# A hybrid decoder step: x in four column pieces, one bias product for the far pages, bias rows on 128 partitions, another order of the first loads

## The chip, the core and the metric

One core of a Trainium2 chip runs the whole program. The metric is the device time of one execution in microseconds; the times of before come from three runs. The core has five engines with a queue each: TensorE (PE, with weight loads listed as PEld), VectorE (DVE), ScalarE (ACT), GpSimd (POOL) and SyncE (SP). SP and ACT issue the DMA transfers.

## What is computed

One layer of a decoder: 256 prompt positions and 8 single-token samples with a cache of 2,048 positions each (16 pages of 128). The input projection `z = x @ w_in` (2048 x 8192) gives queries, keys, values, the input u of a state-space scan and gates. What the change touches is the start of this and the bias of the attention scores:

```
bias = transpose(rel_bias[rel_bucket(q_pos, k_pos)], (2, 0, 1))      # 32 buckets x 8 heads
s = where(causal, q @ k * HEAD_DIM ** -0.5 + bias, NEG_INF)          # two maps per head
p = softmax(s);  p_diff = p[map 0] - lam * p[map 1];  out = p_diff @ v
```

The bucket depends on the distance of query and key alone; from a certain distance (at most 128) on it is the last one. The scan's coefficients come from ssm_a_re, ssm_a_im and ssm_log_dt (32 rows of 128, below "the scan rows"). After the attention and the scan follow projections, a layer norm, a gated feed-forward part with a short convolution, and a second layer norm.

## The kernel before, in words

Each engine has its program in one block (`sync`, `gpsimd`, `tensor`, `scalar`, `vector`), and semaphores order them; the order of all work is written out by hand. The transposed x (16 tiles of 128 x 264: 256 prompt columns and 8 samples) stays in SBUF as the moving operand. Each output tile of the projection (`z_tile`, line 673) is 16 products of a 128x128 weight tile, f32, into one of two PSUM banks; ACT copies it out (`evict`, line 1109). The weights of one tile are 1 MB and lie in a ring of four slots. The order of tiles is `SLOT_ORDER` (line 113): q0 to q7, u0, k0 to k3, u1, k4 to k7, v0, and then a long loop over heads in which v, u and gate tiles alternate with attention, scan and the cache pages. A tile may start when the tile two before it has been evicted (`z_read`) and its weights are in (`ring_in`). The first four weights are issued by SP (`load_weights(sp, 0..3)`); the weights of tile n + 4 are issued by ACT behind the eviction of tile n (line 1130).

SP's queue at the start (lines 357 to 398): x_prompt, x_sample, three loads of scan rows, weights 0 and 1, the bucket table, rel_bias, page table, weight 2, the scan's c, b and state rows, small parameters, weight 3, a copy of state_conv to an output, the Toeplitz rows, and then keys of the cache (line 433 on), which wait for the page numbers, the setup copies and free buffers.

PE at the start (lines 651 to 743): for each of 16 tiles three transposes of x (two of 128 rows, one of the 8 samples), in four PSUM banks in turn; q0; the bias products (below); q1; q2; transposes of the state and c rows; q3; seven transposes of scan parameters; q4; q5; transposes of the padded b rows; then q6, q7, u0, the query rows of the samples, k0 and so on.

ACT at the start (lines 1096 to 1107): it first waits for the scan rows and works on them (Exp, Exp, Sin, Sin, in turn with DVE), and only then copies the 16 transposed tiles of x out of the banks. Between evictions it computes the scan's `turns` and `rotation` tables (line 1146 on, behind `evict(("q", 5))` and `evict(("q", 6))`), for which POOL makes `fractions` (line 589). POOL also multiplies the cache's keys with the broadcast queries (`products`, line 597), DVE reduces them.

The bias: a table with one-hot columns (33 rows: 32 buckets and one for "masked") comes from DRAM. A product of it with rel_bias gives the Toeplitz rows of the 8 heads (line 702, 8 output rows), the bias of the 16 pages (lines 703 to 705, one product for each) and of the new keys (lines 707 to 709, one for each sample, the mask among its columns). Each of these f32 products stands as two instructions in the profile. SP stores the Toeplitz rows to DRAM 128 times per head (`scratch`, line 395) and reads them back skewed, with a row pitch of 383 in place of 384 (line 397), so that each partition gets its own shift.

Of the kernel before, what the change touches and what calls it, by code (L numbers as in the profile page):

```python
# [13 lines left out]
ALU = mybir.AluOpType  # L14
# [6 lines left out]
P = 128  # L21
D = 2048
T = 256
B = 8
# [28 lines left out]
OH_TOEP, OH_PAGE, OH_NEW = 0, 384, 384 + PAGES * P  # L53
OH_COLS = OH_NEW + B * P


def bucket_table():

    def bucket(n):
        n = np.maximum(n, 0)  # L60
        large = 16 + (np.log(np.maximum(n, 1).astype(np.float32) / np.float32(16)) / np.float32(np.log(8.0))
                      * np.float32(16)).astype(np.int32)
        return np.where(n < 16, n, np.minimum(large, NB - 1))

# [8 lines left out]
    k = np.arange(PAGES * P)  # L73
    mark(OH_PAGE + k, PAGES * P - k)
    for b in range(B):
        r = np.arange(P)
        mark(OH_NEW + b * P + r, np.where(r == b, 0, -1))
    return table
# [57 lines left out]
def build(nc, a, out, scratch):  # L136
    with ExitStack() as ctx:
# [83 lines left out]
        table = k_pages[0:NB + 1, 0:OH_COLS]  # L221
# [64 lines left out]
        xs_in, tab_in, par_in, lam_in, st_in = sems("x_in", "table_in", "params_in", "lambda_in", "state_in")  # L286
# [9 lines left out]
        lam_exp, acc_zero = sems("lambda_exp", "pv_sums_zeroed")  # L296
# [46 lines left out]
        def _(sp):  # L343
# [13 lines left out]
            sp.dma_start(x_rows[:, 0:2, :], a["x_prompt"][0].rearrange("(c p) d -> p c d", p=P)).then_inc(xs_in, 16)  # L357
            sp.dma_start(x_rows[0:B, 2, :], a["x_sample"].rearrange("b o d -> (b o) d")).then_inc(xs_in, 16)
            for n, name in enumerate(("ssm_a_re", "ssm_a_im")):
                sp.dma_start(s5_rows[0:PAIRS, n * P:(n + 1) * P],  # L360
                             a[name][0].rearrange("(q g) s -> q (g s)", g=2)).then_inc(rows_in, 16)
            sp.dma_start(small[0:PAIRS, 0:2],
                         a["ssm_log_dt"].rearrange("o (q g) -> (o q) g", g=2)).then_inc(rows_in, 16)
            load_weights(sp, 0)
            load_weights(sp, 1)
            sp.dma_start(table, a["buckets"]).then_inc(tab_in, 16)
            sp.wait_ge(rel_ready, 1)
            sp.dma_start(small[0:NB, 32:32 + H], a["rel_bias"]).then_inc(tab_in, 16)
            sp.dma_start(page_no[0:1, :], a["page_table"].rearrange("(o b) g -> o (b g)", o=1)).then_inc(page_in, 16)
            load_weights(sp, 2)  # L370
# [16 lines left out]
            with nc.allow_non_contiguous_dma("one column each"):  # L387
                sp.dma_start(small[:, 16:24], a["ssm_d"].rearrange("o (t p) -> p (o t)", p=P)).then_inc(lam_in, 16)
                sp.dma_start(small[:, 24:25], a["subln_g"].rearrange("o p -> p o")).then_inc(lam_in, 16)
            load_weights(sp, 3)  # L390

            sp.dma_start(out["conv_sample"][0, :, 0, :], a["state_conv"][0, :, 1, :]).then_inc(out_stored, 16)

            sp.wait_ge(tr_used, KT + 1)
            sp.dma_start(scratch, toep_rows[0:H, :].unsqueeze(1).to_broadcast([H, P, 384])).then_inc(toep_out, 16)
            sp.wait_ge(toep_out, 16)
            sp.dma_start(bias.rearrange("p (h x) -> p h x", h=H),
                         bass.AP(scratch.tensor, P - 1, [[383, P], [384 * P, H], [1, 256]])).then_inc(toep_in, 16)
# [38 lines left out]
            sp.wait_ge(toep_in, 16)  # L437
# [9 lines left out]
            for p in range(4):  # L447
                load_keys(1, p)
            for i in range(H - 1):
# [121 lines left out]
        def _(pool):  # L571
# [34 lines left out]

            fractions(0)
# [38 lines left out]
        def _(pe):  # L646
# [5 lines left out]
            pe.wait_ge(xs_in, 32)  # L652
            for k in range(KT):
                wait(pe, tr_used, k - 3)
                for c in range(2):
                    transpose(bank[k % 4][:, c * P:(c + 1) * P], x_rows[:, c, k * P:(k + 1) * P])
                transpose(bank[k % 4][:, T:N], x_rows[0:B, 2, k * P:(k + 1) * P]).then_inc(tr, 1)
# [42 lines left out]
            pe.wait_ge(tab_in, 32)  # L700
            rel = small[0:NB + 1, 32:32 + H]
            pe.matmul(bank[4][0:H, 0:384], rel, table[:, OH_TOEP:OH_TOEP + 384], start=True, stop=True).then_inc(tr, 1)
            for p in range(PAGES):
                last = pe.matmul(bank[5][:, p * H:(p + 1) * H], table[:, OH_PAGE + p * P:OH_PAGE + (p + 1) * P],
                                 rel, start=True, stop=True)
            last.then_inc(tr, 1)
            for b in range(B):
# [19 lines left out]
            z_tile(("q", 3))  # L727
# [5 lines left out]
            z_tile(("q", 4))  # L733
            z_tile(("q", 5))
            pe.wait_ge(s5_dve, 4)
# [98 lines left out]
            z_tile(("q", 6))  # L834
# [251 lines left out]
        def _(act):  # L1086
# [124 lines left out]
            def copy_sums(b):  # L1211
# [255 lines left out]
        def _(dve):  # L1467
# [254 lines left out]
            dve.wait_ge(toep_in, 16)  # L1722
# [282 lines left out]
```

## Time and profile before

| what | value |
|---|---|
| time, three runs | 1795.48 us median (1793.28 to 1809.72) |
| the profiled execution: time | 1793.65 us |
| the profiled execution: span on the core | 1791.8 us |
| mean granted clock of TensorE | 0.974 |
| PE busy | 1705.2 us, 95% of the span |
| DVE, ACT, POOL busy | 62%, 37%, 23% |
| DMA | 393.5 MB, mean 220 GB/s |

The span runs from the first to the last instruction on the core; the time has 1.85 us around it. PE's share is a mean over stages. Clock 1.00 stands for 2.4 GHz, 0.5 for 1.2 GHz, and values between are means over a stretch. L681 is the product in `z_tile`, L649 the helper for transposes, L1090 ACT's helper for copies.

### The profile page before, as it was taken

The numbers are of one execution on the slowest core, as the hardware profiler recorded it, in microseconds if no ns is written. First come the engines' busy times: TensorE is split into PE (matmuls) and PEld (weight loads), VectorE is DVE, ScalarE is ACT, GpSimd is POOL, SyncE is SP. The second block draws the span as 40 slices with busy tenths as digits, with TensorE's granted clock in tenths as the row PEclk, the third lists the DMA queues.
The fourth block names the chain that finished last, engine by engine and source line by source line (L and its number), as shares of the span: only waits on it lengthen the run. The fifth ranks groups of instructions, "written<-read, shape, count | busy, mean of one in ns | idle before, by whom it ended". The sixth has DMA issues, their size and how long they took to land.

```text
span 1791.8 us, 32340 instructions
## 1 busy us (share of the span) xinstructions
PE 1705.2 (95%) x11806; PEld 1479.0 (83%) x11806; DVE 1102.4 (62%) x1728; ACT 660.9 (37%) x1000; POOL 411.3 (23%) x357
## 2 busy tenths in 40 slices
PE   7899999999999999589997899999999999999996
PEld 5786766666666666389997799999999999999995
DVE  1245678768767663266767467776776776555555
ACT  2021234434433412133343644444445444333333
POOL 1034776766776750000001300000000000000001
PEclk9999999999999999799999799999999999999998
DMA  9776899999999986566665366667766765866651
GB/s 213 167 204 213 288 366 349 362 365 345 365 363 338 359 306 187 177 164 172 181 189 141 94 180 170 170 170 181 188 177 176 188 165 138 213 186 174 184 167 49
DMA packets 556485, 393.51 MB, mean 220 GB/s; under 512 B 25722, under 2 KB 504847, under 8 KB 556079
## 3 DMA queue, kind: packets, MB, share of 16 engines
q1 hardware_dynamic: 424224, 325.07, 60.5%
q10 hardware_dynamic: 132160, 67.11, 13.4%
q8 instruction: 61, 1.00, 0.2%
q14 instruction: 40, 0.33, 0.0%
HBM read 385.47 MB, written 7.02 MB: 219 GB/s over the span
## 4 chain that ended last, share of the span: by engine, by line
PE 90%; DMA 3%; DVE 2%; SPq 2%; ACT 2%; POOL 1%; issue 0%; ACTq 0%; DVEq 0%
PE bank L681 26%; PE bank L999 17%; PE bank L994 17%; PE bank L993 17%; PE bank L669 4%; PE bank L649 2%; DMA weight_ring<-in_w_in 2%; PE bank L764 1%; PE bank L753 1%; SPq L478 1%; PE bank L779 1%; POOL h_lo L641 1%; ACT work L1090 0%; DMA small<-in_ssm_log_dt 0%; DMA work<-in_cache_k 0%
## 5 line engine op out<-in xcount | busy, mean ns | idle before, releaser
L681 PE MATMUL bank<-work,weight_ring 128*128 128x264 f32 x2176 | 535.6, 398 | 7.4 <-DMA weight_ring<-in_w_in 6.9
L681 PEld LDWEIGHTS bank<-work,weight_ring 128*128 128x128 f32 x2176 | 407.8, 193 | 122.6 <-issue 56.9
L1364 ACT ACTIVATE weights_hi<-weight_ring 128x2048 fp32r<-128x2048 f32 (+1 forms) x166 | 309.7, 1866 | 517.6 <-PE bank L994 396.9
L1825 DVE TENSOR_TENSOR weights_lo<-weight_ring,weights_hi 128x2048 fp32r<-128x2048 f32 (+1 forms) x166 | 369.6, 2227 | 114.6 <-ACT weights_hi L1364 65.8
L993 PE MATMUL bank<-h_hi,weights_hi 128*128 128x264 f32 x1376 | 345.9, 289 | 16.1 <-POOL h_lo L641 16.0
L604 POOL TENSOR_TENSOR work<-work 128x512 f32<-128x512 f32 x256 | 319.5, 1278 | 110.4 <-DMA work<-in_cache_k 87.8
L994 PE MATMUL bank<-h_lo,weights_hi 128*128 128x264 f32 x1376 | 341.2, 286 | 0.0
L993 PEld LDWEIGHTS bank<-h_hi,weights_hi 128*128 128x128 f32 x1376 | 261.2, 190 | 21.1 <-issue 10.8
L994 PEld LDWEIGHTS bank<-h_lo,weights_hi 128*128 128x128 f32 x1376 | 261.6, 190 | 0.0
L634 POOL TENSOR_TENSOR work<-work,ffn_scratch 128x1056 f32<-128x1056 f32 x4 | 12.1, 3038 | 1080.5 <-DVE ffn_scratch L1893 1080.5
L1662 DVE TENSOR_REDUCE work<-work 128x8 f32<-128x512 f32 x256 | 163.3, 676 | 42.5 <-POOL work L604 42.4
L999 PE MATMUL bank<-h_hi,weights_lo 128*128 128x264 f32 x1376 | 182.4, 285 | 0.0
L999 PEld LDWEIGHTS bank<-h_hi,weights_lo 128*128 128x128 f32 x1376 | 174.1, 190 | 0.0
L993 PE MATMUL bank<-hidden_hi,weights_hi 128*128 128x264 f32 x688 | 169.7, 284 | 1.8 <-DVE ffn_scratch L1935 1.8
L994 PE MATMUL bank<-hidden_lo,weights_hi 128*128 128x264 f32 x688 | 169.3, 284 | 0.0
L1932 DVE SCALAR_TENSOR_TENSOR ffn_scratch<-bank,conv_and_ln_parameters,ffn_scratch 128x255 f32<-128x255 f32 x86 | 41.5, 483 | 149.0 <-ACT ffn_scratch L1090 148.9
L993 PEld LDWEIGHTS bank<-hidden_hi,weights_hi 128*128 128x128 f32 x688 | 129.5, 188 | 2.1 <-DVE ffn_scratch L1935 2.0
L994 PEld LDWEIGHTS bank<-hidden_lo,weights_hi 128*128 128x128 f32 x688 | 129.4, 188 | 0.0
L1090 ACT ACTIVATE work<-bank 128x264 f32<-128x264 f32 (+9 forms) x128 | 44.2, 363 | 219.5 <-PE bank L681 95.6
L669 PE MATMUL bank<-work 128*16 128x256 f32 x1024 | 80.5, 386 | 22.3 <-DMA work<-in_cache_v 22.3
L999 PE MATMUL bank<-hidden_hi,weights_lo 128*128 128x264 f32 x688 | 91.4, 284 | 0.0
L999 PEld LDWEIGHTS bank<-hidden_hi,weights_lo 128*128 128x128 f32 x688 | 86.7, 188 | 0.0
(255 smaller groups left out, 1895.1 us busy)
## 6 DMA issues: line engine op xcount, KB each, us to landing
weight_ring<-in_w_up SPq DMA_DIRECT2D x86, 1024.0 KB, 5.7
work<-in_cache_k SPq DMA_DIRECT2D x256, 256.0 KB, 6.6
work<-in_cache_v SPq DMA_DIRECT2D x128, 512.0 KB, 6.5
weight_ring<-in_w_in ACTq DMA_DIRECT2D x60, 1024.0 KB, 12.8
weight_ring<-in_w_down SPq DMA_DIRECT2D x32, 1024.0 KB, 5.8
weight_ring<-in_w_out SPq DMA_DIRECT2D x16, 1024.0 KB, 5.8
weight_ring<-in_w_down SPq DMA_DIRECT2D x16, 704.0 KB, 4.7
weight_ring<-in_w_proj_attn SPq DMA_DIRECT2D x16, 512.0 KB, 4.0
```

The costliest lines, as they stand in the source:

```text
L604: pool.tensor_tensor(half_page(2 * n + e), half_page(2 * n + e), q_b[b % 2][:, e * 512:(e + 1) * 512], ALU.mult).then_inc(kq_ready, 1)
L649: return pe.transpose(dst, src, ident[0:k, 0:k])
L669: last = pe.matmul(bank[5][32 * g:32 * g + 16, 0:2 * P], score[b % 3][:, p * 16:(p + 1) * 16], page(v_pages, n)[:, g * 2 * P:(g + 1) * 2 * ...
L681: last = pe.matmul(bank[n % 2][:, 0:N], slot(n % SLOTS, k), tiles[k], start=(k == 0), stop=(k == len(tiles) - 1))
L993: pe.matmul(dst[:, 0:N], weight(w_hi, off, k0 + k), highs[k], start=start and k == 0, stop=False)
L994: last = pe.matmul(dst[:, 0:N], weight(w_hi, off, k0 + k), lows[k], start=False, stop=False)
L999: last = pe.matmul(dst[:, 0:N], weight(w_lo, off, k0 + k), highs[k], start=False, stop=stop and k == len(highs) - 1)
L1090: return act.activation(dst, src, ACT.Copy, scale=scale)
L1364: act.activation(w_hi[:, (j % 2) * KT * P:(j % 2) * KT * P + k_tiles * P].bitcast(F32R), slot3(j, 0, k_tiles).rearrange("p k m -> p (k m)" ...
L1662: dve.tensor_reduce(score[b % 3][:, p * 16 + 8 * e:p * 16 + 8 * e + 8], half_page(2 * n + e).rearrange("p (m d) -> p m d", d=HD), AX.X, AL ...
L1825: dve.tensor_tensor(w_lo[:, cols].bitcast(F32R), slot3(off % SLOTS, 0, k_tiles).rearrange("p k m -> p (k m)"), w_hi[:, cols], ALU.subtract ...
L1932: n1 = ch.did(dve.scalar_tensor_tensor(y[:, 1:T], ps[:, 0:T - 1], par(1), y[:, 1:T], ALU.mult, ALU.add))
```

## The change

x_sample is loaded first, then x_prompt in four pieces of 512 columns with a semaphore each, then weight 0, and only then the scan rows. The table has 768 columns instead of 3,456: one block of 128 columns for all far pages, one for the nearest page, one for the new keys. POOL spreads rel_bias to 128 columns (each head 16 times, `rel_rows`), so the Toeplitz product has 128 output rows; the mask of the new keys is put in by POOL behind ACT's copy. The Toeplitz rows are stored 32 times per head instead of 128, from 128 partitions, and read back in four pieces of 32 partitions. Weights 1, 2 and 3 come ahead of the scan's c, b and state rows, so that q3 runs before the transposes of these, q4, q5 and q6 before the next groups. The copy of state_conv moves behind the first keys of sample 1.

```diff
-OH_TOEP, OH_PAGE, OH_NEW = 0, 384, 384 + PAGES * P
-OH_COLS = OH_NEW + B * P
+OH_TOEP, OH_FAR, OH_PAGE, OH_NEW = 0, 384, 384 + P, 384 + 2 * P
+OH_COLS = OH_NEW + P
+SKEWS = 32
...
-            sp.dma_start(x_rows[:, 0:2, :], a["x_prompt"][0].rearrange("(c p) d -> p c d", p=P)).then_inc(xs_in, 16)
             sp.dma_start(x_rows[0:B, 2, :], a["x_sample"].rearrange("b o d -> (b o) d")).then_inc(xs_in, 16)
+            for j in range(4):
+                cols = slice(j * D // 4, (j + 1) * D // 4)
+                sp.dma_start(x_rows[:, 0:2, cols], a["x_prompt"][0].rearrange("(c p) d -> p c d", p=P)[:, :, cols]
+                             ).then_inc(x_in[j], 16)
+            load_weights(sp, 0)
             for n, name in enumerate(("ssm_a_re", "ssm_a_im")):
...
-            load_weights(sp, 0)
-            load_weights(sp, 1)
             sp.dma_start(table, a["buckets"]).then_inc(tab_in, 16)
             sp.wait_ge(rel_ready, 1)
             sp.dma_start(small[0:NB, 32:32 + H], a["rel_bias"]).then_inc(tab_in, 16)
+            load_weights(sp, 1)
+            load_weights(sp, 2)
             sp.dma_start(page_no[0:1, :], a["page_table"].rearrange("(o b) g -> o (b g)", o=1)).then_inc(page_in, 16)
-            load_weights(sp, 2)
+            load_weights(sp, 3)
...
-            load_weights(sp, 3)
-
-            sp.dma_start(out["conv_sample"][0, :, 0, :], a["state_conv"][0, :, 1, :]).then_inc(out_stored, 16)
 
             sp.wait_ge(tr_used, KT + 1)
-            sp.dma_start(scratch, toep_rows[0:H, :].unsqueeze(1).to_broadcast([H, P, 384])).then_inc(toep_out, 16)
+            sp.dma_start(scratch.rearrange("h p y -> (h p) y")[0:H * SKEWS].rearrange("(g e) y -> g e y", e=H * SKEWS // P),
+                         toep_rows.unsqueeze(1).to_broadcast([P, H * SKEWS // P, 384])).then_inc(toep_out, 16)
             sp.wait_ge(toep_out, 16)
-            sp.dma_start(bias.rearrange("p (h x) -> p h x", h=H),
-                         bass.AP(scratch.tensor, P - 1, [[383, P], [384 * P, H], [1, 256]])).then_inc(toep_in, 16)
+            for p in range(0, P, SKEWS):
+                sp.dma_start(bias[p:p + SKEWS].rearrange("p (h x) -> p h x", h=H),
+                             bass.AP(scratch.tensor, P - 1 - p, [[383, SKEWS], [384 * SKEWS, H], [1, 256]])
+                             ).then_inc(toep_in, 16)
...
             for p in range(4):
                 load_keys(1, p)
+            sp.dma_start(out["conv_sample"][0, :, 0, :], a["state_conv"][0, :, 1, :]).then_inc(out_stored, 16)
...
+            pool.wait_ge(tab_in, 32)
+            pool.tensor_copy(rel_rows.rearrange("p (h r) -> p h r", h=H),
+                             small[0:NB + 1, 32:32 + H].unsqueeze(2).to_broadcast([NB + 1, H, P // H])).then_inc(rel_rows_ready, 1)
+            pool.wait_ge(tr_used, KT + 3)
+            pool.affine_select(out=bias_nw, in_=bias_nw, compare_op=ALU.is_equal, fill=MASK, base=0,
+                               pattern=[[-1, B], [0, H]], channel_multiplier=1).then_inc(new_bias_ready, 1)
             fractions(0)
...
-            pe.wait_ge(xs_in, 32)
+            pe.wait_ge(xs_in, 16)
             for k in range(KT):
+                if k % 4 == 0:
+                    pe.wait_ge(x_in[k // 4], 16)
                 wait(pe, tr_used, k - 3)
...
-            pe.wait_ge(tab_in, 32)
+            pe.wait_ge(rel_rows_ready, 1)
             rel = small[0:NB + 1, 32:32 + H]
-            pe.matmul(bank[4][0:H, 0:384], rel, table[:, OH_TOEP:OH_TOEP + 384], start=True, stop=True).then_inc(tr, 1)
-            for p in range(PAGES):
-                last = pe.matmul(bank[5][:, p * H:(p + 1) * H], table[:, OH_PAGE + p * P:OH_PAGE + (p + 1) * P],
-                                 rel, start=True, stop=True)
+            pe.matmul(bank[4][:, 0:384], rel_rows, table[:, OH_TOEP:OH_TOEP + 384], start=True, stop=True).then_inc(tr, 1)
+            for n, at in enumerate((OH_FAR, OH_PAGE)):
+                last = pe.matmul(bank[5][:, n * H:(n + 1) * H], table[:, at:at + P], rel, start=True, stop=True)
             last.then_inc(tr, 1)
-            for b in range(B):
-                last = pe.matmul(bank[6][:, b * H:(b + 1) * H], table[:, OH_NEW + b * P:OH_NEW + (b + 1) * P],
-                                 rel, start=True, stop=True)
-            last.then_inc(tr, 1)
+            pe.matmul(bank[6][:, 0:H], table[:, OH_NEW:OH_NEW + P], rel, start=True, stop=True).then_inc(tr, 1)
             z_tile(("q", 1))
             z_tile(("q", 2))
+            z_tile(("q", 3))
             pe.wait_ge(tr_used, KT + 3)
...
-            setup_copy(0, toep_rows[0:H, :], bank[4][0:H, 0:384])
+            setup_copy(0, toep_rows, bank[4][:, 0:384])
             act.wait_ge(tr, KT + 2)
-            copy(bias_pg.rearrange("p (x j) -> p x j", j=2),
-                 bank[5][:, 0:PAGES * H].unsqueeze(2).to_broadcast([P, PAGES * H, 2])).then_inc(tr_used, 1)
-            setup_copy(2, bias_nw, bank[6][:, 0:B * H])
+            far, near = (bank[5][:, n * H:(n + 1) * H].unsqueeze(2).to_broadcast([P, H, 2]) for n in range(2))
+            copy(bias_pg[:, 0:(PAGES - 1) * 2 * H].rearrange("p (g h j) -> p g h j", h=H, j=2),
+                 far.unsqueeze(1).to_broadcast([P, PAGES - 1, H, 2]))
+            copy(bias_pg[:, (PAGES - 1) * 2 * H:].rearrange("p (h j) -> p h j", j=2), near).then_inc(tr_used, 1)
+            setup_copy(2, bias_nw.rearrange("p (b h) -> p b h", b=B), bank[6][:, 0:H].unsqueeze(1).to_broadcast([P, B, H]))
...
             dve.wait_ge(mail_read, MAIL["new_scores", 0] + 1)
+            dve.wait_ge(new_bias_ready, 1)
```

In the same way q4 to q7 each come one place earlier against the three groups of transposes behind q3.

## Rows read from the trace of the kernel before

**Rows 1.** The page's part 2, busy tenths in 40 slices of the whole span

```profile
PE   7899999999999999589997899999999999999996
...
PEclk9999999999999999799999799999999999999998
```

**Rows 2.** Waits of PE, 0 to 215 us: total, times, longest (us)

```profile
PE bank L681 <- DMA weight_ring<-in_w_in: 6.9, 1, 6.9
PE bank L764 <- DVE conv_and_ln_parameters L1619: 4.4, 1, 4.4
```

**Rows 3.** PE's timeline, 0 to 215 us: start, length, instructions

```profile
9.66 3.32 PE L649 MATMUL bank<-ident,work 128*128 128x128 f32 x12 [9.66 <-DMA work<-in_x_sample]
13.71 9.91 PE L649 MATMUL bank<-ident,work 128*128 128x128 f32 x36 [0.72 <-ACT work L1090]
24.10 9.62 PE L681 MATMUL bank<-work,weight_ring 128*128 128x264 f32 x32 [0.48 <-ACT work L1090]
33.65 0.81 PE L702 MATMUL bank<-work,small 33*8 33x384 f32 x2
34.39 3.74 PE L704 MATMUL bank<-small,work 33*128 33x8 f32 x32
37.98 2.75 PE L708 MATMUL bank<-small,work 33*128 33x8 f32 x16
...
57.48 2.35 PE L649 MATMUL bank<-ident,work 128*128 128x128 f32 x20
59.67 7.29 PE L681 MATMUL bank<-work,weight_ring 128*128 128x264 f32 x32
...
81.70 9.81 PE L681 MATMUL bank<-work,weight_ring 128*128 128x264 f32 x32 [6.88 <-DMA weight_ring<-in_w_in]
91.35 1.91 PE L649 MATMUL bank<-ident,work 128*128 128x128 f32 x16
```

**Rows 4.** The chain of waits, 0 to 100 us: start, length, what

```profile
2.79 7.52 DMA small<-in_ssm_log_dt
...
50.57 31.00 DMA weight_ring<-in_w_in
```

**Rows 5.** Busy time by stage; columns after POOL: granted clock, DMA share, GB/s

```profile
40.70:50.50 9.80, 9.80 (x34) 7.98 (x34) 0.00 (x0) 0.23 (x1) 0.00 (x0) 0.74 0.74 187
50.50:57.50 7.00, 7.00 (x34) 5.91 (x33) 0.00 (x0) 0.39 (x1) 0.00 (x0) 1.00 0.72 124
...
81.70:91.50 9.80, 9.80 (x34) 7.94 (x35) 0.00 (x0) 0.27 (x1) 0.00 (x0) 0.75 1.08 376
...
200.00:672.00 472.00, 468.74 (x2675) 316.64 (x2675) 346.69 (x609) 168.50 (x372) 325.57 (x276) 1.00 1.01 349
```

**Rows 6.** SP's timeline, 0 to 215 us

```profile
42.88 0.73 SPq L395 DMA_DIRECT2D toeplitz_rows<-work  x1
77.74 0.39 SPq L397 DMA_DIRECT2D work<-toeplitz_rows  x1
```

**Rows 7.** DMA: GB/s over 8 to 16 us, SP's queue over 47 to 78

```profile
GB/s 265 187 120 115 143 136 266 292 289 266 228 294 323 312 305 300 297 292 289 287 294 289 289 289 292 287 292 292 289 287 289 297 292 287 289 287 289 479 351 496
...
q1 hardware_dynamic: 1068, 1.67, 42.7%
q10 hardware_dynamic: 2272, 1.16, 13.5%
```

**Rows 8.** ACT's timeline, 0 to 215 us, and a line of the page's DMA issues

```profile
57.69 17.02 ACTq L338 DMA_DIRECT2D weight_ring<-in_w_in  x1
...
97.65 0.89 ACT L1151 ACTIVATE work<-work,conv_and_ln_parameters 128x256 f32<-128x256 f32 x2
...
105.27 0.40 ACT L1162 ACTIVATE work<-work 128x256 f32<-128x256 f32 x1
...
weight_ring<-in_w_in ACTq DMA_DIRECT2D x60, 1024.0 KB, 12.8
```

**Rows 9.** Waits of PE, 200 to 672 us

```profile
PE bank L822 <- ACT work L1090: 1.6, 6, 0.3
```

More of the change, by code:

```diff
@@ L72, in bucket_table @@
     mark(OH_TOEP + y, 255 - y)
-    k = np.arange(PAGES * P)
-    mark(OH_PAGE + k, PAGES * P - k)
-    for b in range(B):
-        r = np.arange(P)
-        mark(OH_NEW + b * P + r, np.where(r == b, 0, -1))
+    k = np.arange(P)
+    assert len(set(bucket(np.arange(P + 1, PAGES * P + 1)))) == 1
+    mark(OH_FAR + k, PAGES * P - k)
+    mark(OH_PAGE + k, P - k)
+    mark(OH_NEW + k, 0 * k)
     return table
@@ L220, in build @@
         x_rows = work[:, 15488:15488 + 3 * D].rearrange("p (c d) -> p c d", c=3)
-        table = k_pages[0:NB + 1, 0:OH_COLS]
+        table, rel_rows = k_pages[0:NB + 1, 0:OH_COLS], k_pages[0:NB + 1, OH_COLS:OH_COLS + P]
         xs_new, u_mask, y_mask = work[:, 19712:20224], work[:, 20224:20480], work[:, 20480:20736]
@@ L285, in build @@
         qb_in = sems("q_broadcast_in0", "q_broadcast_in1")
-        xs_in, tab_in, par_in, lam_in, st_in = sems("x_in", "table_in", "params_in", "lambda_in", "state_in")
+        x_in = sems(*(f"x_in{j}" for j in range(4)))
+        xs_in, tab_in, par_in, lam_in, st_in = sems("x_sample_in", "table_in", "params_in", "lambda_in", "state_in")
         rows_in, b_in, c_in, x0_in, page_in = sems("scan_rows_in", "b_in", "c_in", "x0_in", "pages_in")
@@ L295, in build @@
         s5_tr, s5_used, s5_act, s5_dve = sems("s5_transposed", "s5_copied", "s5_act_steps", "s5_dve_steps")
-        lam_exp, acc_zero = sems("lambda_exp", "pv_sums_zeroed")
+        lam_exp, acc_zero, rel_rows_ready, new_bias_ready = sems(
+            "lambda_exp", "pv_sums_zeroed", "rel_bias_rows_ready", "new_bias_ready")
         pool_c, dve_c, act_c = sems("pool_chain", "dve_chain", "act_chain")
@@ L436, in _ @@
                 load_keys(0, p)
-            sp.wait_ge(toep_in, 16)
+            sp.wait_ge(toep_in, P // SKEWS * 16)
             sp.wait_ge(mail_read, MAIL["q_rows", 0] + 1)
@@ L699, in _ @@
             z_tile(("q", 0))
-            pe.wait_ge(tab_in, 32)
+            pe.wait_ge(rel_rows_ready, 1)
             rel = small[0:NB + 1, 32:32 + H]
-            pe.matmul(bank[4][0:H, 0:384], rel, table[:, OH_TOEP:OH_TOEP + 384], start=True, stop=True).then_inc(tr, 1)
-            for p in range(PAGES):
-                last = pe.matmul(bank[5][:, p * H:(p + 1) * H], table[:, OH_PAGE + p * P:OH_PAGE + (p + 1) * P],
-                                 rel, start=True, stop=True)
+            pe.matmul(bank[4][:, 0:384], rel_rows, table[:, OH_TOEP:OH_TOEP + 384], start=True, stop=True).then_inc(tr, 1)
+            for n, at in enumerate((OH_FAR, OH_PAGE)):
+                last = pe.matmul(bank[5][:, n * H:(n + 1) * H], table[:, at:at + P], rel, start=True, stop=True)
             last.then_inc(tr, 1)
-            for b in range(B):
-                last = pe.matmul(bank[6][:, b * H:(b + 1) * H], table[:, OH_NEW + b * P:OH_NEW + (b + 1) * P],
-                                 rel, start=True, stop=True)
-            last.then_inc(tr, 1)
+            pe.matmul(bank[6][:, 0:H], table[:, OH_NEW:OH_NEW + P], rel, start=True, stop=True).then_inc(tr, 1)
             z_tile(("q", 1))
             z_tile(("q", 2))
+            z_tile(("q", 3))
             pe.wait_ge(tr_used, KT + 3)
@@ L726, in _ @@
                 last.then_inc(s5_tr, 1)
-            z_tile(("q", 3))
+            z_tile(("q", 4))
             pe.wait_ge(s5_dve, 3)
@@ L732, in _ @@
             last.then_inc(s5_tr, 1)
-            z_tile(("q", 4))
             z_tile(("q", 5))
+            z_tile(("q", 6))
             pe.wait_ge(s5_dve, 4)
@@ L832, in combine @@
                 last.then_inc(mail, 1)
-            z_tile(("q", 6))
             z_tile(("q", 7))
@@ L1719, in _ @@
             dve.wait_ge(mail_read, MAIL["new_scores", 0] + 1)
+            dve.wait_ge(new_bias_ready, 1)
             sc2 = new_sc.rearrange("p (x j) -> p x j", j=2)
             link(dve.tensor_tensor(sc2, sc2, bias_nw.unsqueeze(2).to_broadcast([P, B * H, 2]), ALU.add))
-            dve.wait_ge(toep_in, 16)
+            dve.wait_ge(toep_in, P // SKEWS * 16)
             for i in range(H - 1):
```

## The prediction

> **What bounds the kernel now.** I read the page's 40 slices first: PE is at 9 tenths nearly everywhere, and the low slices stand in the first tenth and around slice 16 [rows 1]. The change touches only the setup, the first 200 us, so I left the rest and asked for PE's waits there. Two stalls stand out: 6.9 us at 74.8, on the weights of the sixth projection tile, and 4.4 us at 164.4, on a scan of DVE [rows 2]. From 200 to 672 us PE is busy 468.7 of 472.0 us [rows 5], and its longest entry in the list of waits is on ACT, 1.6 us over six waits; no wait there is on a DMA [rows 9]. So whatever the setup gains or loses moves the start of a stretch bounded by PE, and reaches the end unless something holds it there.
>
> PE's own timeline tells where the first 100 us go [rows 3]. 12 transposes run at 9.66, then a pause until 13.71, 36 transposes paced at 0.82 us per tile of x, q0 (first query tile) 24.10 to 33.65, 50 small bias instructions to 40.73, q1 to 50.5, and so on to q5 at 81.70. Tiles have two lengths: 7.2 us (q3: 7.29) and 9.6 to 9.8 (q0, q1, q5). The stage table says why: over q1 and over q5 the mean granted clock is 0.74 and 0.75, over q2 it is 1.00 [rows 5]: part of each slow tile ran at 1.2 GHz. Before q1 PE ran 7 us of 8-column products, before q5 it stood idle. q0's excess is read from its length alone.
>
> Last, the chain of waits. It does not begin with x: it begins with small<-in_ssm_log_dt, which lands at 10.31 [rows 4]. ACT's first instructions work on those scan rows (lines 1096 to 1103), and ACT copies the transposed x only after them. The 31.00 us landing of q5's weights is in the same chain.
>
> **The change part by part**, against the profiled execution: span 1791.8, time 1793.65 us.
>
> *Order of the queue.* Before, the scan rows were queued right behind x and ahead of weight 0. Now x_sample, four pieces of x and weight 0 are ahead of them. In SP's queue the packets come out in the order of issue (log_dt issued at 2.79 lands 7.5 us later, when x is through [rows 4]). Weight 0 is 1.05 MB; weights alone move at 287 to 292 GB/s [rows 7], so the rows land 1.05/0.29 = 3.6 us later. Cutting x into pieces keeps its bytes. I bound its cost by 0 and by three more gaps like the one between the end of x's packets (about 7.7) and PE's start at 9.66, 2 us each, so 6 us; I take 0.4, one more issue of SP, since the GB/s row shows no hole between weights 0 and 1. Together 4.0 us later. The early landing of x's first piece lets PE do its first 12 transposes sooner; then the four PSUM banks are full and PE waits for ACT as now. ACT's work from log_dt's landing to the first copy, 3.0 us, and the 36 paced transposes after it stay. So q0 starts at 28.1 instead of 24.10: **+4.0 us**, bounds 0 (rows not held up) and 10. I leave q0's length at 9.6: it could lose or gain 1 to 2 us by where in it the clock rises.
>
> *Bias products.* Now 7.07 us (33.65 to 40.73): 2 instructions for the Toeplitz row, 32 for the 16 pages, 16 for the new keys [rows 3]. After: the same 2 with 128 output rows, 4 for the far and the near page, 2 for the new keys. By these rows: 0.74 + 4 x 0.115 + 2 x 0.163 = 1.5, with 0.1 for a wider weight load 1.6 us. **-5.5 us** (bounds -4.5, if each of the small ones took 0.3 us, and -6). PE now waits for rel_rows, a POOL copy of 33x128: its table and rel_bias stand ahead of weight 1 in the queue, so it can start near 17, while PE is busy until 37; it is hidden unless it took 20 us. Ahead of it on POOL stand only constants (lines 573 to 587), behind it an affine_select of 128x64 and fractions(0), which wants turns that ACT makes after 85. The two broadcasts of ACT instead of one cost at most 0.4 us under q1.
>
> *Clock after them.* With 1.6 us of products in place of 7, I expect PE to keep 2.4 GHz, so q1 takes 7.2 instead of 9.8: **-2.6 us** (bounds 0 and -2.7). I take the full gain because groups of 2.35 us and less of transposes between tiles, as at 57.5, leave the next tile at full clock.
>
> *The Toeplitz store.* Today SP stores 1,536 KB from 8 partitions; issued at 42.88, its end frees SP at 77.74 [rows 6]. In 47 to 78 us the queue of SP moved 1,068 packets at 42.7% of 16 engines, about 7 engines at 0.2 us each, and ACT's queue got only 1.16 MB through beside it [rows 7]; ACT's issue of the next weights lasted 17.02 us [rows 8]. That is why q5's weights took 31 us. The new store has 256 rows of the same length, on 128 partitions: at 7 engines 256 x 0.2 / 7 = 7.3 us, at 16 engines 3.2. Either is over before 52. q5's weights, issued after q1 at about 46, are wanted at 71, so 25 us are there for a load whose median is 12.8 [rows 8]. The read-back is still 1 MB (four pieces instead of one, each on 32 partitions; if that doubles its time, some 10 us more on the queue, still inside the 25). **-6.9 us** of idle, and q5 then follows a busy PE: **-2.6 us** more. Bounds: 0 and -9.5 together. What is late next are q6 and q7, issued at 53 and 60 and wanted at 78 and 87: nothing.
>
> *Moved tiles and stores.* The b transposes now follow q6 instead of q5. From their start (91.35) ACT's turns end 7.2 us later (98.54) and its rotations 14.3 us later (105.67) [rows 3, 8]. Let T be that start in the new order. u0 starts at T + 9.0 and needs q6 evicted (T + 7.6); k0 starts at T + 16.2 and needs q7 evicted (T + 15.1). Cover is 1.1 to 1.4 us: 0, at most 2 us if DVE or POOL are later. Weight 3 moves ahead of the c, b and state rows, 3.6 us later for those, which are wanted 25 us after they land. The table shrinks from 456 to 101 KB: nothing waits for it. conv_sample's store (344 KB) goes from 40 us to SP's queue near 190, between the key loads, where SP waits for DVE anyway: 0, at most 0.7 MB read and written at 349 GB/s = 2 us.
>
> *The stall at 164.4* hangs on a chain that starts at u0's eviction (query rows to DRAM and back, products of POOL, key pages, fractions, scan). All of it starts earlier by the same amount, so the 4.4 us stay; bounds 0 (it is gone, with some 1.6 us that the low clock then costs: -6) and +3.
>
> **Sum:** 4.0 - 5.5 - 2.6 - 6.9 - 2.6 = -13.6; 1793.65 - 13.6 = **1780.0 us**. The median of the runs before is 1795.48, 1.8 above the profiled one (1793.28 to 1809.72), so the gain is 0.75 to 0.85%. A measurement of this kernel tells about 1% from no change.
>
> **A rule against the change.** The Trainium skill, "DMA: Bandwidth & Descriptors", section Bandwidth, says to batch transfers to 1 MiB or more, as each carries a fixed 2.0 us. By its fit (an estimate) 2 MB of x in one transfer is 6.8 us and four of 512 KB one after the other are 12.8, so the forecast would be 1786. The trace speaks against it for queued transfers, which overlap (the unbroken GB/s row); it is the first rival.
>
> **Rivals.**
> 1. *The pieces of x pay their starts in series:* the delay is 10 instead of 4. For it: x was one transfer before, so its pieces are not shown. Against: weights 0 and 1 follow without a hole. 1780 + 6 = 1786.
> 2. *Scan rows are not held up by weight 0:* delay 0. Against: log_dt, a few bytes, took 7.5 us behind x [rows 4]. 1776.
> 3. *The clock still falls after the short bias products:* 1780 + 2.6 = 1782.6.
> 4. *The stall at 164 goes too,* because keys land sooner on freer queues: 1774.
> 5. *The other side: DMA bounds the stretch from 200 to 672.* Its share there is 1.01 at 349 GB/s [rows 5]. If the loads, not PE, set its end, the 13.6 us won ahead of it are given back there, and conv_sample's 0.7 MB comes on top: 1793.65 + 2.0 = 1795.7, slower than the execution profiled. It decides as soon as a load that is released 13.6 us earlier does not land earlier. Against: PE waits for no DMA there [rows 9], and loads are released by consumers that also move.
>
> **How the numbers follow.** Forecast 0.60, rivals 0.09, 0.09, 0.07, 0.09 and 0.06. The forecast's own range is 1776.5 to 1783.5 (1 to 2 us on the delay, 1 us on the bias, 1 to 2 us of clock). From 1771 to 1787 all but rival 5 and ends of the others are held. 1% faster means below 1777.5: rivals 2 and 4 mostly, and a little of the forecast, 0.20. 1% slower means above 1813: 0.02. Within 1%: 0.78.
>
> **What would show it.** In the new profile: ACT's first copy of x near 17, q0 starting near 28, 8 bias instructions in 1.6 us, q1 to q7 at 7.2 us each with granted clock 1.00, no wait on weight_ring before 100, u0 ending near 101, the stall on the scan near 151, and the same stretch of 472 us behind it. A q0 start at 24 or before, or at 32 and later, shows the delay wrong; a q1 of 9.8 the clock; a PE wait on a DMA after 190 would be rival 5.

## The result, and the profile after

The changed kernel takes 1785.27 us (median of 9 runs, 1781.93 to 1789.93); the kernel of before, in 9 runs beside it, 1796.46 (1793.28 to 1809.72). The ratio of the runs is 0.9926, with an interval of 0.9904 to 0.9948: 11.2 us by the medians (0.6%), 0.7% by the ratio. The profiled execution after took 1785.41 us with a span of 1783.6, 8.2 us below the span of before.

PE's timeline after, from the start to 200 us (start, length, instructions); its counterpart is [rows 3]:

```profile
5.56 3.32 PE L663 MATMUL bank<-ident,work 128*128 128x128 f32 x12 [5.56 <-DMA work<-in_x_prompt]
18.36 9.88 PE L663 MATMUL bank<-ident,work 128*128 128x128 f32 x36 [9.48 <-ACT work L1102]
28.73 10.13 PE L697 MATMUL bank<-work,weight_ring 128*128 128x264 f32 x32 [0.48 <-ACT work L1102]
38.79 0.91 PE L718 MATMUL bank<-work 33*128 33x384 f32 x2
39.53 0.51 PE L720 MATMUL bank<-small,work 33*128 33x8 f32 x4
39.90 0.36 PE L722 MATMUL bank<-small,work 33*128 33x8 f32 x2
40.19 21.63 PE L697 MATMUL bank<-work,weight_ring 128*128 128x264 f32 x96
61.66 2.35 PE L663 MATMUL bank<-ident,work 128*128 128x128 f32 x20
...
71.60 14.51 PE L697 MATMUL bank<-work,weight_ring 128*128 128x264 f32 x64
...
157.35 1.91 PE L777 MATMUL bank<-conv_and_ln_parameters,work 128*32 128x256 f32 x4 [5.50 <-DVE conv_and_ln_parameters L1633]
```

The first 12 transposes run at 5.56 instead of 9.66, since the first piece of x is there. Then PE waits 9.5 us for ACT, and the 36 others start at 18.36 instead of 13.71. q0 (L697 is now `z_tile`) starts at 28.73, 4.6 us later than before. The bias products end after 1.4 us (8 instructions), q1 to q3 take 21.6 us together, 7.2 each, and q4 to q6 follow with no wait. q1 runs at full clock (columns after POOL: granted clock, DMA share, GB/s; its counterpart is the first line of [rows 5]):

```profile
40.20:47.40 7.20, 7.20 (x33) 6.18 (x33) 0.00 (x0) 0.48 (x4) 0.30 (x1) 1.00 0.78 206
```

The stall on the scan's chain is still there, in the bracket of the last line of PE's timeline: 5.50 us instead of 4.4 [rows 2]. PE's two long waits in this stretch, total, times and longest:

```profile
PE bank L663 <- ACT work L1102: 10.0, 2, 9.5
...
PE bank L777 <- DVE conv_and_ln_parameters L1633: 5.5, 1, 5.5
```

No wait on weights is in that list any more. The chain of waits names what holds the beginning; columns are start, length, what:

```profile
3.84 6.63 SPq L367
...
10.98 3.85 DMA small<-in_ssm_log_dt
```

Before, small<-in_ssm_log_dt was issued at 2.79 and landed after 7.52 us [rows 4]. Now SP stands 6.63 us in the issue of the first load of scan rows (L367), and log_dt goes out at 10.98 and lands at 14.83. Weight 0, issued at 3.19, landed 11.1 us later: log_dt comes 0.5 us behind it. The Toeplitz store and its read-back in SP's timeline, against [rows 6]:

```profile
40.25 0.65 SPq L399 DMA_DIRECT2D toeplitz_rows<-work  x1
47.46 2.79 SPq L403 DMA_DIRECT2D work<-toeplitz_rows  x4
```

From the issue of the store to that of the read-back it is 7.2 us instead of 34.9.

Lined up instruction by instruction, PE is 12.5 us ahead of before from q7 on (u0 ends at 102.1, before at 114.6) until the scan's stall, and 11.4 behind it. In the profiled execution 3.7 us of these are lost at one place in the loop over heads. PE's waits from 186 to 660 us hold a line that [rows 9] has no counterpart for:

```profile
PE bank L685 <- DMA work<-in_cache_v: 0.4, 1, 0.4
```

and the stage table around it (columns as above) shows what followed:

```profile
616.10:622.50 6.40, 5.97 (x43) 3.55 (x42) 5.08 (x9) 1.62 (x2) 3.06 (x3) 1.00 1.03 387
622.50:624.80 2.30, 2.03 (x15) 1.44 (x12) 1.62 (x4) 0.61 (x4) 2.09 (x2) 1.00 1.03 409
624.80:631.60 6.80, 6.80 (x19) 3.86 (x21) 4.48 (x8) 0.62 (x4) 5.61 (x6) 0.50 1.07 370
```

A value page was 0.43 us late, a group of small products came next, and then PE ran 6.8 us at the lower level of its clock, 1.2 GHz. Of the other profiled kernels below only one has such a wait (0.5 us), and no drop of the clock behind it, so it is not shown that the late page brought the drop.

### The profile page after: what moved, and what is told of

It reads as the page before. It is cut to its first block, busy times and chain, and to the rows that moved or that the text cites. A ratio compares the mean times of both kernels' runs of the same rounds, so it can differ in the third digit from the quotient of the medians.

```text
span 1783.6 us, 32270 instructions
## 1 busy us (share of the span) xinstructions
PE 1698.3 (95%) x11764; PEld 1472.7 (83%) x11764; DVE 1102.7 (62%) x1728; ACT 660.4 (37%) x1001; POOL 411.5 (23%) x359
## 4 chain that ended last, share of the span: by engine, by line
PE 90%; SPq 3%; DVE 2%; ACT 2%; DMA 1%; POOL 1%; issue 0%; ACTq 0%; DVEq 0%
PE bank L697 27%; PE bank L1011 18%; PE bank L1005 17%; PE bank L1006 17%; PE bank L685 4%; PE bank L663 2%; PE bank L777 1%; PE bank L766 1%; SPq L486 1%; PE bank L792 1%; DMA work<-in_cache_v 1%; POOL h_lo L655 1%; ACT work L1102 0%; DMA work<-in_cache_k 0%; SPq L367 0%
## 5 line engine op out<-in xcount | busy, mean ns | idle before, releaser
L697 PE MATMUL bank<-work,weight_ring 128*128 128x264 f32 x2176 | 532.6, 397 | 0.5 <-ACT work L1102 0.5
L697 PEld LDWEIGHTS bank<-work,weight_ring 128*128 128x128 f32 x2176 | 405.9, 192 | 114.7 <-issue 50.0
L1102 ACT ACTIVATE work<-bank 128x264 f32<-128x264 f32 (+8 forms) x129 | 44.1, 361 | 198.3 <-PE bank L697 100.4
```

The costliest lines, as they stand in the source:

```text
L697: last = pe.matmul(bank[n % 2][:, 0:N], slot(n % SLOTS, k), tiles[k], start=(k == 0), stop=(k == len(tiles) - 1))
L1102: return act.activation(dst, src, ACT.Copy, scale=scale)
```

## The experiments

All of them are the changed kernel with the edit shown, unless the text says otherwise. Ratios are against runs of the kernel of before on the same chip (17, 19 and 7 runs in the three groups, medians 1796.27, 1797.85 and 1796.33); they are not the quotients of the medians, from which they differ by up to 0.2%.

**Scan rows ahead of weight 0.**

```diff
-            load_weights(sp, 0)
             for n, name in enumerate(("ssm_a_re", "ssm_a_im")):
...
+            load_weights(sp, 0)
```

> The changed kernel with the three loads of scan rows moved ahead of weight 0 (still behind x). Theory (ACT's scan rows set when x is copied, and they wait for weight 0): log_dt lands near 10.3 instead of 14.85, q0 starts near 24.2 instead of 28.73, everything to 190 us shifts by -4.5, the time by -4.5 against the changed kernel. Rival (the pieces of x or PE's clock set q0's start): q0 stays at 28 to 29, time unchanged.

Measured: 1782.84 us, ratio 0.9922 (0.9905 to 0.9938). PE's timeline:

```profile
14.85 9.88 PE L663 MATMUL bank<-ident,work 128*128 128x128 f32 x36 [5.67 <-ACT work L1102]
25.21 9.02 PE L697 MATMUL bank<-work,weight_ring 128*128 128x264 f32 x32 [0.48 <-ACT work L1102]
```

and a line of its chain of waits:

```profile
4.30 7.07 DMA small<-in_ssm_log_dt
```

log_dt lands at 11.37, the transposes resume 3.5 us sooner and q0 starts at 25.21, so ACT's scan rows set q0's start, as supposed; the rival falls. All of PE's setup from q1 on is 4.6 us ahead of the changed kernel (q0 itself took 9.02 instead of 10.13). By the medians the time moved by 2.4 us only, and the intervals of the two ratios overlap, so the end does not show these 4.6. This execution gave back 3.9 us behind 200 us, 1.6 each at 486 and at 1503 us, where its granted clock falls for 3.4 us and that of before doesn't.

**Scan rows ahead of everything.**

```diff
+            for n, name in enumerate(("ssm_a_re", "ssm_a_im")):
...
             sp.dma_start(x_rows[0:B, 2, :], a["x_sample"].rearrange("b o d -> (b o) d")).then_inc(xs_in, 16)
             for j in range(4):
...
-            for n, name in enumerate(("ssm_a_re", "ssm_a_im")):
...
```

> The same three loads ahead of everything, x included. Theory: log_dt lands near 4 to 5, x's first piece near 7, ACT copies from about 8 on, PE is paced by its transposes (0.82 us for each of 16 tiles), q0 starts at 20 to 21, the time is 8 us under the changed kernel (about 1777). Rival: weight 0 or the last piece of x is then what q0 waits for, and it starts at 23 or later.

Measured: 1773.04 us (1772.65 to 1777.11), ratio 0.9876 (0.9860 to 0.9893). PE's timeline:

```profile
6.77 13.16 PE L663 MATMUL bank<-ident,work 128*128 128x128 f32 x48 [6.77 <-DMA work<-in_x_prompt]
20.41 9.88 PE L697 MATMUL bank<-work,weight_ring 128*128 128x264 f32 x32 [0.48 <-ACT work L1102]
```

ACT is through with the scan rows and takes its first copy at 8.03, before PE has filled the four banks, so all 48 transposes run in one block, and q0 starts at 20.41, 8.3 us before the changed kernel's. Here the four pieces of x are worth something for the first time. This kernel beats both. Of the 12.2 us between its profiled execution and that of the changed kernel 8.6 stand at u0; 3.6 are the late page and the low clock at 622 us of the latter, which it does not have.

**x in one transfer, with the scan rows first.**

```diff
-            for j in range(4):
...
+            sp.dma_start(x_rows[:, 0:2, :], a["x_prompt"][0].rearrange("(c p) d -> p c d", p=P)).then_inc(x_in[0], 16)
...
-                if k % 4 == 0:
-                    pe.wait_ge(x_in[k // 4], 16)
+                if k == 0:
+                    pe.wait_ge(x_in[0], 16)
```

> Scan rows ahead of everything, and x in one transfer again. Theory (the four pieces pay only once ACT is free early): x lands near 10 to 11, PE's transposes then take 13 us in a row, q0 starts at 24 to 25 instead of 20.4: +4 against the kernel with the rows first and x in pieces. Rival: the pieces never pay, q0 stays near 20.4.

Measured: 1778.12 us, ratio 0.9876 (0.9852 to 0.9901). PE's timeline:

```profile
10.45 13.16 PE L660 MATMUL bank<-ident,work 128*128 128x128 f32 x48 [10.45 <-DMA work<-in_x_prompt]
24.09 10.17 PE L694 MATMUL bank<-work,weight_ring 128*128 128x264 f32 x32 [0.48 <-ACT work L1099]
```

x lands 3.7 us later than its first piece did and q0 starts 3.7 us later. That is the price of one transfer, once ACT is free. As a whole the pieces are the slower way: with both kernels issuing x from 2.51 on, the last piece landed at 12.36 and the one transfer at 10.31, but PE can start on the first piece. The medians differ by 5.1 us, but they come from two groups of runs, and the ratios are the same; the setup's 3.7 us are the safer number.

**The small bias products again, 16 and 8.**

```diff
-            for n, at in enumerate((OH_FAR, OH_PAGE)):
-                last = pe.matmul(bank[5][:, n * H:(n + 1) * H], table[:, at:at + P], rel, start=True, stop=True)
+            for n in range(PAGES):
+                at = OH_FAR if n < PAGES - 1 else OH_PAGE
+                last = pe.matmul(bank[5][:, n * H:(n + 1) * H], table[:, at:at + P], rel, start=True, stop=True)
...
-            pe.matmul(bank[6][:, 0:H], table[:, OH_NEW:OH_NEW + P], rel, start=True, stop=True).then_inc(tr, 1)
+            for b in range(B):
+                last = pe.matmul(bank[6][:, b * H:(b + 1) * H], table[:, OH_NEW:OH_NEW + P], rel, start=True, stop=True)
+            last.then_inc(tr, 1)
...
-            far, near = (bank[5][:, n * H:(n + 1) * H].unsqueeze(2).to_broadcast([P, H, 2]) for n in range(2))
+            far, near = (bank[5][:, n * H:(n + 1) * H].unsqueeze(2).to_broadcast([P, H, 2]) for n in (0, PAGES - 1))
```

> The changed kernel with 16 page products and 8 new-key products again (the same small table read over and over). Theory: 18 products more, 36 instructions at 0.115 to 0.163 us, +5.5 us, and the clock falls under q1 again, which takes 9.8 instead of 7.2: +2.6; together +8. Rival 1: only the products cost, +5.5, and q1 stays at 7.2 to 7.3. Rival 2: the clock costs more than one tile.

Measured: 1800.12 us (10 runs), ratio 1.0018 (1.0005 to 1.0032), 15 us above the changed kernel. PE's timeline:

```profile
39.37 3.63 PE L721 MATMUL bank<-small,work 33*128 33x8 f32 x32
42.85 2.29 PE L724 MATMUL bank<-small,work 33*128 33x8 f32 x16
45.08 24.58 PE L697 MATMUL bank<-work,weight_ring 128*128 128x264 f32 x96
```

The products take 5 us more, and the next three tiles 24.6 instead of 21.6, because the clock fell under q1:

```profile
45.10:52.00 6.90, 6.90 (x19) 5.43 (x19) 0.00 (x0) 0.22 (x1) 0.30 (x1) 0.57 0.41 114
```

At u0 this kernel is 7.8 us behind the changed one, which is the +8. The profiled execution (1798.23) ends 12.8 us behind that of the changed kernel, so 5 more are lost later, in the loop over heads, and the stage table shows where:

```profile
358.60:365.10 6.50, 6.23 (x37) 3.95 (x34) 3.80 (x8) 2.03 (x9) 2.37 (x3) 1.00 1.04 412
365.10:368.50 3.40, 3.40 (x9) 2.59 (x9) 3.30 (x6) 0.00 (x0) 3.40 (x4) 0.50 1.07 389
433.40:436.80 3.40, 3.40 (x9) 2.68 (x9) 3.16 (x5) 0.00 (x0) 3.40 (x4) 0.50 1.07 384
501.60:505.00 3.40, 3.40 (x9) 2.31 (x8) 2.67 (x4) 0.00 (x0) 3.32 (x4) 0.51 1.06 383
```

Three times, 68.3 us apart, PE runs 3.4 us at 1.2 GHz (clock 0.50, and 1.00 in the stretch just ahead). The loop has the same instructions in both kernels; only the time at which it starts is another. Each drop costs 1.7 us. The other runs bear it out: the mean granted clock is 0.9716 over all ten and 0.9769 over the changed kernel's nine. A stretch at half the clock costs PE half its length, so the difference of 0.0053 over 1785 us makes an estimated 9.5 us; with the 5 us of products that makes 14.5, and the averages of the times (1799.57 and 1785.33) lie 14.2 us apart.

**The store of 1,536 KB, from eight partitions.**

```diff
-SKEWS = 32
+SKEWS = 128
...
-                         toep_rows.unsqueeze(1).to_broadcast([P, H * SKEWS // P, 384])).then_inc(toep_out, 16)
+                         toep_rows[0:P:P // H, :].unsqueeze(1).to_broadcast([H, SKEWS, 384])).then_inc(toep_out, 16)
```

> The changed kernel with the Toeplitz store of before: 1,536 KB from 8 partitions, one read-back. Theory: the store takes some 30 us on 8 engines, ACT's issue of weights blocks, q5 waits for its weights some 5 to 10 us and then runs 2.6 us longer at the lower clock: +8 to +12. Rival (the order of the queue alone removed that wait, as weights 0 to 3 and four tiles lead): no wait on weight_ring, time unchanged.

Measured: 1783.50 us (8 runs), ratio 0.9938 (0.9913 to 0.9963), no wait on weights. Two of the eight took 1793.35 and 1795.45, at a mean granted clock of 0.973 and 0.971 against 0.976 to 0.979 in the others. By itself this speaks for the rival. SP's timeline says why it doesn't settle it:

```profile
43.13 0.72 SPq L399 DMA_DIRECT2D toeplitz_rows<-work  x1
62.86 0.39 SPq L403 DMA_DIRECT2D work<-toeplitz_rows  x1
```

From store to read-back it is 19.7 us and not 34.9. The rows lie 16 partitions apart here, and before they lay in partitions 0 to 7. So a second run restored the store in full.

**The store as it was.** POOL spreads the heads the other way, so that partitions 0 to 7 hold one row of each head, and the store takes these (SKEWS is 128 here too):

```diff
+                         toep_rows[0:H, :].unsqueeze(1).to_broadcast([H, SKEWS, 384])).then_inc(toep_out, 16)
...
-            pool.tensor_copy(rel_rows.rearrange("p (h r) -> p h r", h=H),
+            pool.tensor_copy(rel_rows.rearrange("p (r h) -> p r h", h=H),
```

> The changed kernel with the store of before in full: 1,536 KB from eight neighbouring partitions (0 to 7), one read-back. The earlier run took its eight rows from partitions 16 apart, and its packets took about 126 ns instead of 229. Theory (the store holds q5's weights back): it lasts some 30 us, ACT's weights get one 512-byte packet for each 1,536-byte one on eight engines, q5 waits 5 to 10 us and is 2.6 us slower: +8 to +12 against the changed kernel. Rival (the new order alone is enough): no wait on weight_ring, no change.

Measured: 1793.08 us (10 runs), ratio 0.9973 (0.9955 to 0.9991), 7.8 us above the changed kernel. SP's timeline, then one line of ACT's and one of PE's:

```profile
39.77 1.12 SPq L399 DMA_DIRECT2D toeplitz_rows<-work  x1
74.82 0.39 SPq L403 DMA_DIRECT2D work<-toeplitz_rows  x1
```

```profile
54.17 17.03 ACTq L341 DMA_DIRECT2D weight_ring<-in_w_in  x1
```

```profile
78.85 17.09 PE L697 MATMUL bank<-work,weight_ring 128*128 128x264 f32 x64 [7.74 <-DMA weight_ring<-in_w_in]
```

The store lasts 35 us again, ACT stands 17.03 us in an issue as before [rows 8], q5 waits 7.74 us, and it and q6 take 17.1 us together instead of 14.5. At u0 PE is 2.7 us ahead of the kernel of before instead of 12.5: the store was worth 9.8 us, and the new order of weights and tiles does not replace it.

**The kernel of before with 384 KB from eight neighbouring partitions.** Changed are the store (line 395) and its read-back, which comes in four pieces as in the changed kernel, with the two waits for it; the cut shows the store:

```diff
-            sp.dma_start(scratch, toep_rows[0:H, :].unsqueeze(1).to_broadcast([H, P, 384])).then_inc(toep_out, 16)
+            sp.dma_start(scratch.rearrange("h p y -> (h p) y")[0:H * 32].rearrange("(h e) y -> h e y", e=32),
+                         toep_rows[0:H, :].unsqueeze(1).to_broadcast([H, 32, 384])).then_inc(toep_out, 16)
...
```

> The kernel of before with the store alone cut to 32 rows per head (384 KB, still from partitions 0 to 7, four read-backs). Theory (the bytes through eight partitions are the cost, not their spread): the store takes 7 to 9 us, q5's weights come in time, q5 runs at full clock: -9.5 against before. Rival (the spread over 128 partitions is what helps): q5 still waits some us, gain under 5.

Measured: 1793.41 us (10 runs), ratio 0.9976 (0.9959 to 0.9993). SP's timeline:

```profile
43.62 0.74 SPq L395 DMA_DIRECT2D toeplitz_rows<-work  x1
54.16 2.55 SPq L399 DMA_DIRECT2D work<-toeplitz_rows  x4
```

10.5 us from store to read-back, and PE has no wait on weights: a quarter of the bytes is enough, without the spread over 128 partitions. In its setup this execution wins 9.6 us from the end of q1 to u0, but its bias products ran at the lower clock and took 2.6 us more, and between 190 and 680 us the granted clock fell six times where before it fell once. 4.4 us of the 9.6 are left by the medians.

**The stall on the scan.** Scan rows first, and POOL's fractions(3) ahead of page 6:

```diff
-                if p == 8:
+                if p == 6:
                     fractions(3)
```

> Scan rows ahead of everything, and POOL's fourth table of fractions made before the products of page 6 instead of page 8. Theory (the stall of PE at 143 to 148 us ends with a scan of DVE that waits for a rotation, which waits for POOL behind the key pages 6 and 7): fractions(3) come some 8 us sooner, the 5.1 us stall and the 1.7 us of low clock behind it go: -5 to -7 against the kernel with the rows first. Rival: the key pages are late for DVE too, the stall only moves, -2 or less.

Measured: 1771.65 us (1768.23 to 1773.91), ratio 0.9837 (0.9809 to 0.9865). PE's timeline:

```profile
142.95 1.05 PE L777 MATMUL bank<-conv_and_ln_parameters,work 128*32 128x256 f32 x4
143.93 21.41 PE L697 MATMUL bank<-work,weight_ring 128*128 128x264 f32 x95
```

The four products that had waited 5 us start at once, and PE is 27.4 us ahead of before at 190 us, 7.1 more than with the scan rows first alone (20.3). At the end of this execution it is 20.7, and the times do not tell the two kernels apart (the intervals of the ratios 0.9837 and 0.9876 overlap). The granted clock took the rest: from 273 to 653 us it fell five times, where before it fell once. The first three:

```profile
273.40:276.80 3.40, 3.40 (x9) 2.55 (x9) 3.30 (x6) 0.00 (x0) 3.40 (x4) 0.50 1.07 393
341.60:345.00 3.40, 3.40 (x9) 2.52 (x8) 2.92 (x5) 0.00 (x0) 3.32 (x5) 0.51 1.07 385
409.90:413.30 3.40, 3.40 (x8) 2.19 (x8) 2.53 (x4) 0.00 (x0) 3.32 (x4) 0.50 1.05 387
```

Ahead of the first of these stands this, in PE's timeline:

```profile
269.55 0.48 PE L792 MATMUL bank<-work 64*128 64x128 f32 x2
269.97 0.61 PE L843 MATMUL bank<-small,work 128*128 128x4 f32 x4
270.85 0.41 PE L835 MATMUL bank<-work,ones 128*128 128x32 f32 x2 [0.28 <-ACT work L1102]
271.19 1.05 PE L777 MATMUL bank<-conv_and_ln_parameters,work 128*32 128x256 f32 x4
272.17 1.12 PE L766 MATMUL bank<-work 32*128 32x256 f32 x4
```

These are 3.7 us without one 128x264 product: scores, combine and denominators of the attention, then cx and bu, the scan's products with its c and b rows. Each of the three drops begins within 0.7 us of the end of such a group. The same group stands in each iteration, in each kernel, and alone it is not enough: in the changed kernel five of them, from 218 to 490 us, pass without a drop. An iteration lasts 66.8 us without a drop and 68.5 with one, and these drops come 68.3 us apart, so that behind a first drop the next one finds the next group.

**The group cut in two.** The fractions as above, and cx and bu moved into the gate tile behind them:

```diff
-                cx(t, 1)
-                bu(t, 3)
-                z_tile(tiles[3], now(3, 4, 5) if whole else now(4, 5, 6, 7))
+                z_tile(tiles[3], now(3, 4, 5) if whole else now(4, 5, 6, 7), {2: lambda: (cx(t, 1), bu(t, 3))})
```

> Scan rows first, fractions early, and in the loop over heads the four cx and four bu products moved from ahead of a gate tile into its middle. Theory (the gain of the fractions is given back because the granted clock falls behind the 3.7 us group of scores, combine, denominators, cx and bu, 1.65 us each time, in some iterations): with the group cut to 1.6 us no drop follows it, the setup's -27 us against before reach the end, near 1766 to 1768. Rival 1 (the drops have nothing to do with this group): they come again, 1771 to 1772. Rival 2: the scan is late by its later bu, PE waits for DVE in each iteration, slower than 1773.

Measured: 1765.96 us (1764.64 to 1767.41), ratio 0.9819 (0.9792 to 0.9846). From 200 to 600 us the granted clock is 1.00 throughout, and one drop follows at 621; PE is 27.9 us ahead of before at 200 us and 26.2 at the end. It waits for no scan there, so rival 2 falls. It is the fastest kernel of the study, 1.8% under the one of before, and its four runs lie within 2.8 us. That the cut is what kept the clock up is likely, not shown: the interval of this ratio overlaps that of the kernel with the fractions alone, and the profiled execution with the scan rows first alone, where the group is whole, has no drop from 200 to 540 us either. The averages of four runs each point its way: a mean granted clock of 0.9785 against 0.9765, which by the estimate above is 3.6 us of the 5.4 between the times.

**The same cut in the changed kernel alone.**

> The changed kernel with the same cut of that group and nothing else. Theory (what is missing between the -11.5 us at 200 us and the end, and the spread of the runs from 1782 to 1790, is the clock in the loop): no drop near 556 and 625, the time 1780 to 1782 with a spread of 3 us. Rival: unchanged near 1785.

Measured: 1784.53 us, four runs of 1780.04, 1784.36, 1784.71 and 1784.89, ratio 0.9925 (0.9898 to 0.9953). The expectation, 1780 to 1782, missed: only one run is there. It is the profiled one, which has no drop from 200 to 690 us and whose lead, 11.4 us at 209, is 13.6 at the end. The three others are where the changed kernel is, and they were not profiled, but their mean granted clock is on record: 0.978, 0.979 and 0.978, not below the 0.977 of the first. So the 4.3 to 4.9 us that they are longer are not the clock's; what they lose stays open.

**conv_sample's copy at its old place**, ahead of the Toeplitz store.

> The changed kernel with the copy of state_conv back at its old place, ahead of the Toeplitz store. Theory (its 0.7 MB cost nothing at either place): q5 to q7 still find their weights, the time stays within 2 us of the changed kernel. Rival (it belongs to what held q5's weights back, or to what delays cache pages at 190): q5 waits for weights, or the pages come sooner; a change of 3 us or more.

Measured: 1783.95 us (1781.71 to 1785.44), ratio 0.9918 (0.9889 to 0.9947). No wait on weights, no wait on cache pages, nothing that can be told from the changed kernel's time. Its place costs nothing either way.

## Why the prediction was right, point by point

The forecast was 1780.0 us, 13.6 under one execution; measured are 11.2 between medians. 1785.27 lies outside the forecast's own range (1776.5 to 1783.5) and inside the wide one (1771 to 1787). 2.8 us of the distance come from where the sum started: the profiled execution of before (1793.65) was near the fastest of its nine, and the median of these is 1796.46. The other 2.4 are gain that did not come. Runs of the changed kernel alone spread over 8 us, so the time by itself could not have told the sum from a neighbour, rival 1 (1786) for one; what bears it out are the terms. By the trace they are 12.5 us at u0 against the 13.6 of the sum.

- *Scan rows behind weight 0.* Forecast +4.0, measured +4.63 (24.10 to 28.73). Moving them back ahead of weight 0 took 3.52 us off q0's start, where the sum had 3.6 for weight 0; the 1.11 that stay with x's pieces ahead had been put at 0.4. log_dt did land behind weight 0, as forecast; where it waited was another place: I had its packets wait in the queue, and it was SP that stood 6.63 us in an issue. Rival 1, x's pieces in series with q0 6 us later still, falls: with 48 transposes in one block PE never waited for a piece after the first. Rival 2, no delay by weight 0, falls with the 3.52 us. The rule of the Trainium skill on batches of 1 MiB ("DMA: Bandwidth & Descriptors", section Bandwidth) doesn't decide here: four pieces of 512 KB in a queue let q0 start 3.7 us sooner than one of 2 MB. The fixed 2.0 us and the fit that the prediction took from the same page stand there for another path, that of loads issued through GpSimd (section "Anatomy of one DMA — SWDGE (gpsimd) path"); of the four pieces here, issued on SP, the last one landed 2.05 us later than the one transfer, where that estimate had 6.
- *q0's length.* Left at 9.6, it took 10.13, 0.5 us more, within the 1 to 2 us allowed.
- *Bias products.* Forecast -5.5, measured -5.6 (7.0 to 1.4), and undone +5.
- *The clock under q1.* Forecast -2.6, measured -2.6 (9.8 to 7.2), and undone +3.0 over the next three tiles. Rival 3 falls.
- *The Toeplitz store.* Forecast -6.9 and -2.6; both waits are gone, and the store put back in full costs 9.8 at u0. My reason was bytes through few engines; the runs show that both fewer bytes (before with 384 KB) and other partitions (1,536 KB from rows 16 apart) suffice each.
- *The moved tiles, POOL's copy, the store of conv_sample.* Forecast 0. PE waits for none of them.
- *The stall on the scan.* I let it stay at 4.4; it grew by 1.05 us, within its bound of 3, and why stays open. Rival 4 (it goes by itself) falls. An edit aimed at it removed it.
- *From 200 us on.* I let the setup's gain pass whole. At 200 us PE was 11.4 us ahead, and the profiled execution ended 8.2 ahead. This is the term that the sum lacked: what the loop makes of a start at another time. The sign named for rival 5 (DMA bounds the stretch), a wait of PE on a DMA after 190, did come, once and for 0.43 us. As what sets the time the rival falls, since leads of 20 and 28 us in other kernels reach the end all but whole (20.5 and 26.2).

## What to carry to other kernels

Moving the loads that feed one engine ahead helps only if that engine is free to use them: follow the chain of waits to its first line, and put what it names at the head of the queue (here three loads of 32 KB in all, worth 8 us before q0). A large store from a few partitions can hold up another engine's loads (here it cost PE 9.8 us) without appearing as anyone's work; its issue lines on SP and the length of the next issues on ACT give it away. A gain of some us ahead of a long loop may not reach the end: where a group of small products stands in the loop, look at the granted clock behind it, at 1.7 us for each drop here.

## What the runs showed of the hardware beyond the expected

- The same 1,536 KB from eight rows took 19.7 us between store and read-back when the rows lay 16 partitions apart, and 35 us from partitions 0 to 7. The Trainium skill, "SBUF — State Buffer", section "Door 1: The DMA port swizzle", has DMA bandwidth depend on how many of 16 ports the partitions reach; by its formula partitions 0 to 7 lie on two ports and 0, 16, ... 112 on four. The trace's 35.05 to 19.73, a factor of 1.8, comes near to that of the ports; the ports themselves no run here shows.
- PE fell to 1.2 GHz in the loop without standing idle: it was busy 6.23 of the 6.50 us ahead of the first drop shown, the last 3.7 of these with products of 4 to 256 columns, some of 32 or 64 rows. The drops came 68.3 us apart, three in a row in two of the profiled executions; from 201 to 540 us the others had two, one or none.
- SP's issue of a 16 KB load lasted 6.63 us right behind x (2 MB) and weight 0 (1 MB), and 0.62 us with x alone ahead of it. In three of the kernels with the scan rows further ahead it is the table of buckets that stands behind weight 0, and its issue lasted 4.70, 6.88 and 6.40 us.
